# One half tile of the long convolution ahead of the turning of finished tiles, and the first unit of the second pointwise projection by fp32 matmuls

## The diff under test

Half tile 5 is issued right after half tile 4; all turning comes behind it, in the order: tiles 0 to 3, half tiles 0 to 3, half tiles 4 and 5, then tile 4. ScalarE copies half tile 5 ahead of tile 4. The first unit of the second projection is no longer split: TensorE multiplies it straight from `raw` by the unsplit Silu output `zz[0]`, with 8 fp32 matmuls of 512 columns in place of 24 fp32r ones. So one `split_hi`, one `split_lo`, one `act_hi` copy and one `act_lo` remainder fall away; the split that follows counts for two on `hi_done` and `lo_done`. `zz` has four buffers in place of two, so ScalarE's wait for `z_lo` ahead of pieces 2 and 3 goes too. The load that reuses the first unit's slot (the third expert unit) waits also for `unit_done` of that unit.

```diff
--- before.py
+++ after.py
@@ -188,7 +188,7 @@
         halves = work[:, 2304 + SLICED * T:4352].rearrange("p (q u) -> p q u", q=HALVES)
         tap_rows = mat_ring[0:TAP_ROWS, :, :].rearrange("p b n -> p (b n)")[:, 0:P * HALVES]
         sg = [work[:, 4352:4864], work[:, 4864:5376]]
-        zz = [work[:, 0:512], work[:, 512:1024]]
+        zz = [work[:, 512 * i:512 * (i + 1)] for i in range(4)]
         xTf = work[:, 0:2048].rearrange("p (c t) -> p c t", c=KD)
         moe_s = [work[:, 0:512], work[:, 512:1024]]
         moe_p = [work[:, 1024:1536], work[:, 1536:2048]]
@@ -333,13 +333,13 @@
             act.wait_ge(landed[k % RAW], 16 * turn + 16 * (k // RAW + (2 if k >= U_PW2 else 1)))
             if k >= SPLIT:
                 act.wait_ge(unit_done, RAW * turn + k - SPLIT + 1)
-            act.activation(hi_unit(k), raw[:, k % RAW, :], ACT.Copy).then_inc(hi_done, 1)
+            act.activation(hi_unit(k), raw[:, k % RAW, :], ACT.Copy).then_inc(hi_done, 2 if k == U_PW2 + 1 else 1)
 
         def split_lo(dve, k, turn=0):
 
             dve.wait_ge(hi_done, RAW * turn + k + 1)
             dve.tensor_tensor(lo_unit(k), raw[:, k % RAW, :], hi_unit(k).bitcast(F32),
-                              ALU.subtract).then_inc(lo_done, 1)
+                              ALU.subtract).then_inc(lo_done, 2 if k == U_PW2 + 1 else 1)
 
         def gathered_part(xg, r, pair):
 
@@ -358,6 +358,8 @@
                 sp.wait_ge(half_done, RAW * turn + k - U_PW2 + 1)
             elif k >= RAW:
                 sp.wait_ge(lo_done, RAW * turn + k - RAW + 1)
+                if isinstance(turn, int) and RAW * turn + k == U_PW2 + RAW:
+                    sp.wait_ge(unit_done, U_PW2 + 1)
             sp.dma_start(raw[:, k % RAW, :].rearrange("p (r n) -> p r n", r=src.shape[1]),
                          src).then_inc(landed[k % RAW], 16)
 
@@ -740,23 +742,21 @@
             copy_sum(2)
             copy_half(2)
             copy_half(3)
-            tick(U_PW2 - 2)
+            tick(U_PW2 - 1)
             copy_half(4)
+            copy_half(5)
             copy_sum(4)
-            copy_half(5)
-            tick(U_PW2 - 1)
             for j in range(4):
                 act.wait_ge(ln_turned, j + 1)
-                if j >= 2:
-                    act.wait_ge(z_lo, j - 1)
                 for m in range(2):
                     c = 2 * j + m
-                    act.activation(zz[j % 2][:, T * m:T * (m + 1)].rearrange("p (u v) -> p v u", v=2),
+                    act.activation(zz[j][:, T * m:T * (m + 1)].rearrange("p (u v) -> p v u", v=2),
                                    ps[:, j, T * m:T * (m + 1)].rearrange("p (v u) -> p v u", v=2), ACT.Silu,
                                    bias=vecT[:, c, V_LNB:V_LNB + 1],
                                    scale=vecT[:, c, V_LNG:V_LNG + 1]).then_inc(z_silu, 1)
-                act.wait_ge(z_silu, 2 * (j + 1))
-                act.activation(act_hi[:, 512 * j:512 * (j + 1)], zz[j % 2], ACT.Copy).then_inc(z_hi, 1)
+                if j:
+                    act.wait_ge(z_silu, 2 * (j + 1))
+                    act.activation(act_hi[:, 512 * j:512 * (j + 1)], zz[j], ACT.Copy).then_inc(z_hi, 1)
             for j in range(N_PW2):
                 tick(U_PW2 + j)
 
@@ -1102,12 +1102,10 @@
                 dve.tensor_scalar(xs[:, t, :].rearrange("p (b n) -> p b n", b=2), ps[:, 4 + 2 * t:6 + 2 * t, :],
                                   lnmv[:, t, 0:1], rstd[:, t:t + 1],
                                   ALU.subtract, ALU.mult).then_inc(ln_ready, 1)
-            tick(U_PW2 - 2)
-            for j in range(4):
-                if j == 2:
-                    tick(U_PW2 - 1)
-                dve.wait_ge(z_hi, j + 1)
-                dve.tensor_tensor(act_lo[:, 512 * j:512 * (j + 1)], zz[j % 2],
+            tick(U_PW2 - 1)
+            for j in range(1, 4):
+                dve.wait_ge(z_hi, j)
+                dve.tensor_tensor(act_lo[:, 512 * j:512 * (j + 1)], zz[j],
                                   act_hi[:, 512 * j:512 * (j + 1)].bitcast(F32), ALU.subtract).then_inc(z_lo, 1)
             for j in range(N_PW2 - 1):
                 tick(U_PW2 + j)
@@ -1486,26 +1484,25 @@
                 if q == 4:
                     pe.wait_ge(half_copied, 2)
                 if q == 5:
-                    pe.wait_ge(pool_step, len(POOL_ORDER))
-                    pe.wait_ge(conv_copied, 2)
-                    pe.wait_ge(half_copied, 4)
-                    for t in range(TT):
-                        for c in range(4):
-                            ins = turn_tile(c, t)
-                        ins.then_inc(conv_turned, 1)
-                    for t in range(TT):
-                        for p in range(4):
-                            turn_half(p, t)
+                    pe.wait_ge(conv_copied, 1)
                 half_tile(q)
+            pe.wait_ge(pool_step, len(POOL_ORDER))
+            pe.wait_ge(conv_copied, 2)
+            pe.wait_ge(half_copied, 4)
+            for t in range(TT):
+                for c in range(4):
+                    ins = turn_tile(c, t)
+                ins.then_inc(conv_turned, 1)
+            for t in range(TT):
+                for p in range(4):
+                    turn_half(p, t)
+            pe.wait_ge(half_copied, 6)
+            for t in range(TT):
+                for p in (4, 5):
+                    turn_half(p, t)
             pe.wait_ge(conv_copied, 3)
             for t in range(TT):
-                turn_tile(4, t)
-            pe.wait_ge(half_copied, 5)
-            for t in range(TT):
-                turn_half(4, t)
-            pe.wait_ge(half_copied, 6)
-            for t in range(TT):
-                turn_half(5, t).then_inc(conv_turned, 1)
+                turn_tile(4, t).then_inc(conv_turned, 1)
             spin(9, 0)
             for t in range(TT):
                 pe.wait_ge(ln_ready, t + 1)
@@ -1514,8 +1511,17 @@
                     ins = pe.transpose(ps[:, c // 2, to:to + P], xs[:, t, P * c:P * (c + 1)], ident)
                     if t == TT - 1 and c % 2:
                         ins.then_inc(ln_turned, 1)
-            for j in range(N_PW2):
-                pe.wait_ge(z_lo, j + 1)
+            pe.wait_ge(landed[U_PW2 % RAW], 16 * (U_PW2 // RAW + 2))
+            for r in range(2):
+                pe.wait_ge(z_silu, r + 1)
+                for t in range(TT):
+                    for half in range(2):
+                        ins = pe.matmul(ps[:, 4 + 2 * t + half, :], zz[0][:, T * r + P * t:T * r + P * (t + 1)],
+                                        raw[:, U_PW2 % RAW, D * r + 512 * half:D * r + 512 * (half + 1)],
+                                        start=r == 0, stop=False)
+            ins.then_inc(unit_done, 1)
+            for j in range(1, N_PW2):
+                pe.wait_ge(z_lo, j)
                 to_stream(U_PW2 + j, j, N_PW2, 4)
 
             spin(9, 0)
```

## The computation

```python
def conformer_conv(h, w_pw1, b_pw1, w_dw, b_dw, ln_g, ln_b, w_pw2, b_pw2):
    u = jax.nn.glu(h @ w_pw1 + b_pw1, axis=-1)
    u = causal_depthwise_conv(u, w_dw) + b_dw
    u = jax.nn.silu(layernorm(u, ln_g, ln_b))
    return u @ w_pw2 + b_pw2
```

## The kernel as it stood

| | us |
|---|---|
| median of 3 runs | 1471.72 (1471.4 to 1472.3) |
| the profiled execution | 1472.03 |
| its span, first to last instruction | 1470.2 |
| TensorE busy | 1429.7 (97% of the span) |
| VectorE busy | 1189.6 (81%) |
| ScalarE busy | 941.6 (64%) |
| GpSimd busy | 141.9 (10%) |
| mean granted TensorE clock | 0.991 of full |

### Profiler output for the unedited kernel

The page is one execution under the profiler, slowest core; times in us unless marked ns, Lnnn a source line. Parts: engine busy times, 40 slices in busy tenths (PEclk is TensorE's granted clock), DMA queues, the critical chain, the costliest instruction groups (busy, mean ns, idle before and its releaser), DMA issues.

```text
span 1470.2 us, 18735 instructions
## 1 busy us (share of the span) xinstructions
PE 1429.7 (97%) x7652; PEld 1232.1 (84%) x7653; DVE 1189.6 (81%) x935; ACT 941.6 (64%) x729; POOL 141.9 (10%) x168
## 2 busy tenths in 40 slices
PE   7899999999979999999999999999999999999997
PEld 7898999988977888888888888888888888888885
DVE  3776655545986798899899899889989989988996
ACT  4534444434754677777777777767777767777774
POOL 0320453000950000000000000000000000000000
PEclk9999999999999999999999999999999999999999
DMA  6834676565355599999999999999999999999993
GB/s 223 266 130 160 209 251 238 184 197 177 116 189 184 203 359 373 379 354 370 339 355 371 375 366 360 360 351 357 370 371 350 365 352 364 346 376 385 360 358 139
DMA packets 206200, 438.60 MB, mean 298 GB/s; under 512 B 8561, under 2 KB 53745, under 8 KB 205345
## 3 DMA queue, kind: packets, MB, share of 16 engines
q1 hardware_dynamic: 203328, 427.95, 81.4%
q0 software_dynamic: 2784, 9.44, 1.7%
HBM read 430.02 MB, written 7.34 MB: 297 GB/s over the span
## 4 chain that ended last, share of the span: by engine, by line
PE 90%; DVE 3%; POOL 2%; SPq 2%; issue 2%; ACT 1%; DMA 0%; POOLq 0%; DVEq 0%; ACTq 0%
PE ps L1290 28%; PE ps L1292 28%; PE ps L1291 28%; POOL work L561 2%; PE ps L1627 2%; PE ps L1364 1%; DVE w_lo L341 1%; PE ps L1556 1%; PE ps L1557 1%; PE ps L1348 1%; SPq L361 1%; PE ps L1570 0%; PE ps L1571 0%; SPq L414 0%; ACT xs L701 0%
## 5 line engine op out<-in xcount | busy, mean ns | idle before, releaser
L341 DVE TENSOR_TENSOR w_lo<-raw,w_hi 128x2048 fp32r<-128x2048 f32 x399 | 921.8, 2313 | 176.6 <-ACT w_hi L336 174.5
L336 ACT ACTIVATE w_hi<-raw 128x2048 fp32r<-128x2048 f32 x399 | 763.9, 1916 | 255.0 <-PE ps L1292 238.3
L1290 PE MATMUL ps<-w_hi,xT_hi 128*128 128x512 f32 (+1 forms) x960 | 373.5, 389 | 1.4 <-DVE xT_lo L1174 1.4
L1292 PE MATMUL ps<-w_hi,xT_lo 128*128 128x512 f32 (+1 forms) x960 | 367.8, 383 | 0.0
L1291 PE MATMUL ps<-w_lo,xT_hi 128*128 128x512 f32 (+1 forms) x960 | 367.0, 382 | 0.0
L1290 PE MATMUL ps<-w_hi,act_hi 128*128 128x512 f32 x600 | 235.2, 392 | 4.9 <-DVE act_lo L1110 3.7
L1291 PE MATMUL ps<-w_lo,act_hi 128*128 128x512 f32 x600 | 234.3, 391 | 0.0
L1292 PE MATMUL ps<-w_hi,act_lo 128*128 128x512 f32 x600 | 234.3, 390 | 0.0
L1290 PEld LDWEIGHTS ps<-w_hi,xT_hi 128*128 128x128 f32 x960 | 180.5, 188 | 36.8 <-DVE w_lo L341 2.3
L1292 PEld LDWEIGHTS ps<-w_hi,xT_lo 128*128 128x128 f32 x960 | 180.4, 188 | 36.1
L1291 PEld LDWEIGHTS ps<-w_lo,xT_hi 128*128 128x128 f32 x960 | 180.7, 188 | 33.4
(11 more groups left out here) (219 smaller groups left out, 945.9 us busy)
## 6 DMA issues: line engine op xcount, KB each, us to landing
raw<-in_od_moe_w SPq DMA_DIRECT2D x336, 1024.0 KB, 6.6
raw<-in_ev_ffn_w SPq DMA_DIRECT2D x33, 1024.0 KB, 5.3
raw<-in_ev_w_in SPq DMA_DIRECT2D x14, 1024.0 KB, 10.1
raw<-in_od_w_pw SPq DMA_DIRECT2D x12, 1024.0 KB, 5.2
conv_mats<-mat_ring POOLq DMA_DIRECT2D x24, 256.0 KB, 4.8
raw<-conv_mats SPq DMA_DIRECT2D x6, 1024.0 KB, 4.8
raw<-in_ev_w_out SPq DMA_DIRECT2D x4, 1024.0 KB, 4.7
h<-in_x SPq DMA_DIRECT2D x2, 512.0 KB, 3.9
```

The source lines that it names most:

```text
L336: act.activation(hi_unit(k), raw[:, k % RAW, :], ACT.Copy).then_inc(hi_done, 1)
L341: dve.tensor_tensor(lo_unit(k), raw[:, k % RAW, :], hi_unit(k).bitcast(F32), ALU.subtract).then_inc(lo_done, 1)
L1290: pe.matmul(into, a_hi, b_hi, start=start, stop=False)
L1292: return pe.matmul(into, a_lo, b_hi, start=False, stop=stop)
```

## Timing with the edit

Change in run time: -0.62%.

| | before | after |
|---|---|---|
| median | 1471.56 us (4 runs) | 1462.58 us (4 runs, 1462.09 to 1462.85) |
| the profiled execution | 1472.03 | 1462.09 |
| its span | 1470.2 | 1460.3 |
| mean granted TensorE clock | 0.991 | 0.995 |

The ratio of the times is 0.9938, with a 95% interval from 0.9924 to 0.9952: 9.0 us faster, to 1462.6 us, where 8.4 us and 1463.3 were forecast.

The account below looks back on a forecast made before the run. TensorE holds 90% of the chain that ended last, so only its waits or low-clock stretches pay. Savings of 4.44 + 3.68 + 0.27 = 8.4 us from the median 1471.72 give 1463.3 us, range 1461.0 to 1467.0.

Parts of the forecast that it names:

- Order of the turning: Ahead of the statistics: half tile 5 fills TensorE's idle, VectorE's second statistics pair starts without waiting; 4.44 us saved.
- Nothing between the turned `xs` and the unit: Second projection's start: TensorE no longer waits for split, rounded copy and remainder; 3.68 us saved.
- Price of the fp32 matmuls: First unit of the second projection: eight fp32 matmuls take 6.9 us (7.2 kept) against 7.17 before; 0.27 us saved.
- The other units and the loads at no cost: Rest of the projection and expert loads: three units take 16.32 us as before, no load later than before.
- The gather at no change: Gather after the router: clock effect taken as 0, bounds 2.5 us saved to 0.8 us lost.
- Rival 1: Turning stretches: low clock for some 3.4 us slows throwaway matmuls or first unit, costing 1.7 us: 1465.0 us; chance 0.13.
- the rule behind it: TensorE's turning: transposes do not count as busy time for the clock gate as matmuls do, so the clock could fall.

Follow-up runs that it names:

- e1_order: Kernel before with only the new order of half tile 5, the turning and the copies, every unit still split: 1467.32 us.
- e4_two: Changed kernel with the second unit of the second projection unsplit as well: 1465.04 us.
- e7_fill_before: Kernel before with 2 and 3 more throwaway matmuls in TensorE's two router waits: 1469.50 us.
- e6_fill: Changed kernel with 2 and 3 more throwaway matmuls in TensorE's two router waits: 1460.71 us.
- e10_late_after: Changed kernel with GpSimd's bias sum moved behind the remainders: 1461.87 us.
- e5_nospin: Changed kernel without the nine throwaway matmuls ahead of the turning of `xs`: 1464.49 us.
- run 16: Not a run label: in "In that run 16 transposes", "that run" is e5_nospin and 16 counts the transposes.
- e8_order_late_fill: Kernel before with the new order, GpSimd's bias sum behind the remainders and throwaway matmuls filling the router waits, every unit split: 1461.95 us.
- e3_late_bias: Kernel before with only GpSimd's bias sum moved behind all four remainders: 1468.11 us.
- e2_unsplit: Kernel before with only the first unit of the second projection unsplit, half tile 5 in the old order: 1467.79 us.

## Looking back

### Why the prediction came out

- **Order of the turning, 4.44 us**: right. From the first statistics to their sum it was 7.07 us before and 2.53 after, 4.54 less; e1_order shows it alone. What is late next is VectorE's last tap, as said.
- **Nothing between the turned `xs` and the unit, 3.68 us**: right, 0.11 us of idle is left, so 3.57.
- **Price of the fp32 matmuls, 6.9 to 7.2 us**: right. From 431.34 to the end of the projection at 454.64 are 23.30 us; less 16.32 for the other three units, 6.98 are left, 0.87 for each fp32 matmul of 512 columns. So 0.19 saved, not 0.27. That an unsplit unit is dearer by 1.5 us at the high level is what e4_two lost.
- **The other units and the loads at no cost**: right. TensorE waits for no split; the third expert unit's load is issued at 438.52, with the fourth right behind it, and the expert passes take 983.0 us in both kernels.
- **The gather at no change**: this is the term that was off. It was taken as 0 within bounds of -2.5 and +0.8, and it gave 1.15 us between the two profiles; e7_fill_before saved 2.7 there, a little more than the bound. e6_fill and e7_fill_before show that this was the clock. That the change brings it is not shown: e10_late_after has the changed kernel's stage (31.09 us) and its instructions from E to M, and took 24.06 there, longer than the kernel before. Of the difference of the medians, 9.0 us, the stage explains 8.3. The other 0.7 is within the interval of the ratio, and how much of it the gather gives in the executions that were not profiled is not shown. So the terms of the stage carry the forecast; that the median came as near as 0.7 us is luck as far as the clock goes.
- **Rival 1 and the rule behind it**: no stretch of the Conformer module is at the low level after the change. The nine throwaway matmuls ahead of the turning of `xs` have a part in that: without them (e5_nospin) the level fell at about 425.7, 1.2 us into the idle in their place. In that run 16 transposes from 428.92 on, and 0.1 us of the fp32 unit, are all that TensorE did between this idle and the rise at about 432.5, so here transposes went with the level coming up. The Trainium skill (TensorE: Matmul & The Clock Gate, Part 4: PE-mode transpose) says that the high level does not engage for transposes; this trace shows the level rising behind nearly nothing else, and the measurement decides.
- **Not seen ahead**: that the second half of the change mostly undid the damage of one badly placed bias sum. With the sum moved, all splits kept and the same order, the stage is 0.36 us longer than with the unsplit unit (e8_order_late_fill). The prediction named the slow split and its cause, but did not ask what the split would cost without it.

### What to carry to other kernels

Where an engine waits for an operand to be prepared, dearer instructions on the raw operand can be worth it, but only for as long as the wait lasts: price them against the idle, and use no more of them than cover it. First look why the preparation is slow; here moving one GpSimd sum brought most of the same time. And read what the clock did after each idle. A stretch at the low level costs half its length, here 1.7 us behind an idle of 3.7 and 2.7 us in the gather of the kernel before, and it can sit in a stage that the change doesn't touch.

### What the hardware showed beside that

VectorE's split of a unit takes 2.28 us alone and 4.25 beside GpSimd's sums, which run for about 2.1 us of it: it loses nearly all of the time for which both work. After 3.7 us of idle TensorE's level fell or had fallen in both kernels that have it (before, e1_order), after 1.87 us it did not (e3_late_bias). But the length of the last idle alone does not tell it: in e5_nospin the level fell 1.2 us into one, and ahead of the gather it fell in the second of two waits, of 0.94 and 1.52 us, in the kernel before, and stayed up over the same two in e2_unsplit. The start of the statistics, ahead of all that was changed, lies between 423.0 and 425.9 us in these profiles; what moves it was not looked into, and it is part of the spread of the times above.
